# Six down projections in pairs by Strassen's products, with the residual kept in DRAM, and one pooling projection moved ahead of the first convolution

## The chip, the cores and the metric

The kernel runs on the 8 NeuronCores of one Trainium2 chip. Each core takes half of one of four prompts (1024 tokens, and 30 columns of history ahead of them) and 16 of 128 sample sequences of 4 tokens (64 tokens), so it works on 1088 tokens. No core waits for another. The metric is the device time in microseconds of the slowest core. Of a core's engines, TensorE (PE) multiplies, VectorE (DVE) and ScalarE (ACT) work elementwise, GpSimd (POOL) issues the weight loads and does some adds, and SyncE (SP) issues the other transfers. All of them have programs of their own and meet at semaphores.

## What is computed

```
def sq_relu_mlp(h, w_up, w_down):
    a = jax.nn.relu(jnp.einsum('btd,df->btf', h, w_up))
    return jnp.einsum('btf,fd->btd', a * a, w_down)
...
        xp = xp + yp
        xp = xp + sq_relu_mlp(rmsnorm(xp, norm_ffn_g[l]), w_up[l], w_down[l])
...
    y_prompt = rmsnorm(xp, final_norm_g)[:, N_META:]
```

There is one layer, with a model width of 2048 and a hidden width of 8192. Ahead of the MLP stands a mixer: an input projection, a gated depthwise convolution with layer norm (1024 channels), pooling over windows of 2 to 16 tokens (1024 channels), and an output projection. The sum of the input and the mixer's output is the residual, on which the MLP's output is added. Weights are f32 in DRAM and become bf16 as they are loaded; products accumulate in f32.

## The kernel before

Channels lie on the 128 partitions, tokens along the free dimension. One core's work is a chain of stages on TensorE. In the front, the entries of a table `MAIN` set the order in every engine's program: `g`, `a` and `x` are input projections of 128 channels (gate, value, pooling), `cv` a convolution, `ln` a layer norm's two sums, `pm` a pooling matmul. A convolution reads four shifted copies R of the gated values, which SyncE makes with SBUF-to-SBUF transfers (`load_r`, L360 to L364). Then comes the output projection (L611).

The MLP is cut into 8 groups of 1024 hidden channels. A group has an up stage, which makes 8 chunks of 128 hidden channels, squared and in bf16 (the tiles `ATP`), and a down stage, which multiplies them into 16 chunks of 128 output channels. Group 0's up stage and all down stages are plain: one bank of PSUM for each block of 512, 512 and 64 tokens, 8 matmuls each in the down stage (L685), and VectorE adds the bank to the residual `X1`, which lies in SBUF as f32 for the whole time (L1142). The last down stage goes through the tokens in four passes of 320, 288, 256 and 224 (`PASSES`), since the final norm follows pass by pass.

The up stages of groups 1 to 7 use Strassen's seven products (L634) for a 2 x 2 split: of the weights into two output chunks and two halves of the contraction, of the activations into two halves of the contraction and two of the tokens (544 each, `HALF`). A pair of output chunks takes two sub-steps k, each for 272 columns (`SUB`) of both token halves. A sub-step's products m3, m4, m1, m6, m5, m2, m7 are 8 matmuls each, in four banks P, Q, R, S. ACT copies m3 out of P (L880). VectorE then makes `e` (Q plus the copy, L1218), `f` (R plus e, L1221), the sums of the next pair's weight blocks (L1204, L1206, L1208), `g` (e and f minus P and Q, L1227) and `z` (R and S plus g, L1231). ACT takes the middle two quarters from P and Q by itself (L889), applies relu to the outer two (L893) and squares the whole (L898). TensorE waits for the copy ahead of m5, for e ahead of m2, and for f ahead of m7. The five sums of the activations (`T6`, `T7`, `T1` and two in place) are made once, in the down stage of group 0 (L1182 to L1190).

Weights come in blocks of 1 MB in DRAM and 512 KB in SBUF. In the MLP they go round a ring of six places, so a pair's two blocks are issued by GpSimd (L414) when TensorE has left the two of three pairs before. SyncE's queue has nothing to do between the two copies of history behind the output projection (L388, L389) and the outputs at the end (L395).

## Time and profile before

| | us |
|---|---|
| median of 3 runs (lowest to highest) | 1304.44 (1303.56 to 1306.38) |
| the profiled execution | 1302.79 |
| its span on the slowest core | 1301.7 (the others from 1298.3) |
| TensorE busy in it | 1256.2 (97%) |
| VectorE busy | 682.1 (52%) |
| ACT busy | 411.6 (32%) |
| matmuls of L685 (all plain down stages and group 0's up) | 470.4 |
| matmuls of L634 (Strassen's products) | 365.5 |

Times in the profile are of one execution on its slowest core, in microseconds from the span's start unless marked ns. Matmuls overlap at their ends, so their starts tell more than their durations. An engine's idle time costs something only where the chain that ended last runs through it.

### The profile page before, as it was taken

What the parts mean: (1) busy time and instruction counts of PE and PEld (TensorE: products, weight loads), DVE (VectorE), ACT (ScalarE), POOL (GpSimd) and SP (SyncE); (2) the same over time, 40 slices, a digit from 0 to 9 for tenths busy, and PEclk for the clock granted to TensorE, in tenths of its full rate; (3) what the DMA queues carried; (4) which work ended last, traced back from release to release, by engine and by line L of the source; (5) the groups of instructions that cost most, each with busy time, mean ns of one, the idle gap of its engine ahead of it and who ended that gap; (6) DMA issues with size and microseconds to landing.
All of it is one profiled execution on the core that took longest, in us unless ns stands there. A gap on an engine that the chain in (4) does not pass through costs nothing.

```text
span 1301.7 us, 25996 instructions; the slowest of 8 cores (1298.3 to 1301.7 us)
## 1 busy us (share of the span) xinstructions
PE 1256.2 (97%) x9443; PEld 767.1 (59%) x9544; DVE 682.1 (52%) x1085; ACT 411.6 (32%) x698; POOL 159.2 (12%) x236
## 2 busy tenths in 40 slices
PE   4999999999999999999999999999999999999995
PEld 1544545444444446855864784585477468558785
DVE  4657766644435575544534644553464455345356
ACT  4635665463342101400420240041033014103575
POOL 1222021000000000000000000000000000000263
PEclk9999999999999999999999999999999999999998
DMA  9979765597148444444454454354344444444626
GB/s 209 216 140 230 145 141 114 115 283 140 34 71 134 69 78 76 72 82 68 79 82 76 71 87 77 65 85 78 67 81 82 70 76 83 80 67 82 98 82 195
DMA packets 43786, 136.12 MB, mean 105 GB/s; under 512 B 4576, under 2 KB 14944, under 8 KB 43104
## 3 DMA queue, kind: packets, MB, share of 16 engines
q0 software_dynamic: 25488, 89.73, 42.1%
q1 hardware_dynamic: 18176, 44.73, 12.2%
q8 instruction: 81, 1.33, 0.4%
q14 instruction: 41, 0.34, 0.1%
HBM read 201.37 MB, written 12.11 MB: 164 GB/s over the span
## 4 chain that ended last, share of the span: by engine, by line
PE 90%; issue 3%; DVE 2%; DMA 2%; ACT 1%; SPq 1%; DVEq 0%; POOL 0%; ACTq 0%; POOLq 0%
PE psum L685 35%; PE psum L634 28%; PE psum L497 10%; PE psum L611 9%; PE psum L671 4%; PE psum L566 2%; DMA arena<-xs 1%; DMA arena<-w_in 1%; PE psum L590 1%; DMA arena<-arena 0%; DVE arena L1252 0%; DVE arena L1035 0%; DVE arena L1041 0%; DVE arena L951 0%; ACT arena L923 0%
## 5 line engine op out<-in xcount | busy, mean ns | idle before, releaser
L685 PE MATMUL psum<-arena 128*128 128x512 bf16 (+5 forms) x3144 | 470.4, 310 | 4.8 <-ACT arena L732 1.2
L685 PEld LDWEIGHTS psum<-arena 128*128 128x128 bf16 x3200 | 251.9, 98 | 224.4 <-issue 3.5
L634 PE MATMUL psum<-arena 128*128 128x272 bf16 x3136 | 365.5, 279 | 0.9
L634 PEld LDWEIGHTS psum<-arena 128*128 128x128 bf16 x3136 | 305.9, 98 | 58.6 <-issue 2.7
L1142 DVE TENSOR_TENSOR arena<-psum,arena 128x512 f32<-128x512 f32 (+1 forms) x384 | 192.6, 532 | 268.5 <-PE psum L685 215.6
L497 PE MATMUL psum<-arena 128*128 128x512 bf16 (+1 forms) x1046 | 165.4, 318 | 4.8 <-DMA arena<-w_in 1.8
L880 ACT ACTIVATE arena<-psum 128x272 f32<-128x272 f32 x56 | 22.2, 397 | 417.1 <-PE psum L634 401.0
L497 PEld LDWEIGHTS psum<-arena 128*128 128x128 bf16 x1056 | 83.2, 98 | 87.2 <-issue 9.4
L611 PE MATMUL psum<-arena 128*128 128x512 bf16 (+1 forms) x754 | 117.4, 316 | 1.2 <-ACT arena L842 0.4
L889 ACT ACTIVATE arena<-psum 128x544 f32<-128x544 f32 x56 | 34.9, 624 | 201.2 <-DVE arena L1227 201.2
L611 PEld LDWEIGHTS psum<-arena 128*128 128x128 bf16 x768 | 57.6, 98 | 61.0 <-issue 0.5
L414 POOL DMA_DIRECT2D arena<-w_up x64 | 33.8, 529 | 422.8 <-PE psum L685 279.9
L414 POOL DMA_DIRECT2D arena<-w_down x64 | 33.7, 531 | 412.0 <-PE psum L634 250.5
L1227 DVE TENSOR_TENSOR arena<-arena,psum 128x544 f32<-128x544 f32 x56 | 40.4, 722 | 70.1 <-PE psum L634 70.1
L898 ACT ACTIVATE arena<-arena 128x1088 bf16<-128x1088 f32 x56 | 62.2, 1110 | 8.5 <-ACT arena L893 0.4
L671 PE MATMUL psum<-arena 128*128 128x512 bf16 (+1 forms) x376 | 58.9, 316 | 0.4
L951 DVE TENSOR_TENSOR arena<-arena 128x512 f32<-128x512 f32 (+1 forms) x75 | 44.7, 596 | 17.8 <-ACT arena L856 13.2
L1218 DVE TENSOR_TENSOR arena<-psum,arena 128x272 f32<-128x272 f32 x56 | 24.7, 442 | 53.3 <-PE psum L634 53.3
L864 ACT ACTIVATE arena<-arena 128x512 bf16<-128x512 f32 (+1 forms) x48 | 28.4, 591 | 65.6 <-DVE arena L1142 65.6
L1231 DVE TENSOR_TENSOR arena<-psum,arena 128x544 f32<-128x544 f32 x56 | 40.6, 725 | 15.2 <-PE psum L634 15.0
L671 PEld LDWEIGHTS psum<-arena 128*128 128x128 bf16 x384 | 28.9, 98 | 30.9 <-issue 1.1
L478 POOL TENSOR_TENSOR arena<-arena 128x640 f32<-128x640 f32 (+3 forms) x25 | 38.3, 1532 | 27.0 <-ACT arena L917 25.7
(83 smaller groups left out, 840.4 us busy)
## 6 DMA issues: line engine op xcount, KB each, us to landing
arena<-w_up POOLq DMA_DIRECT2D x64, 512.0 KB, 6.3
arena<-w_down POOLq DMA_DIRECT2D x64, 512.0 KB, 7.4
arena<-arena SPq DMA_DIRECT2D x32, 400.0 KB, 7.2
arena<-w_in POOLq DMA_DIRECT2D x24, 512.0 KB, 11.3
arena<-xr SPq DMA_DIRECT2D x4, 2176.0 KB, 14.0
arena<-xs SPq DMA_DIRECT2D x16, 512.0 KB, 11.5
arena<-w_out POOLq DMA_DIRECT2D x16, 512.0 KB, 6.7
y<-arena SPq DMA_DIRECT2D x4, 640.0 KB, 3.2
```

The source lines that it names most:

```text
L414: eng.dma_start(out=RING[SLOT[b]], in_=src).then_inc(s_w[SLOT[b]], 16)
L478: eng.tensor_tensor(out=acc, in0=acc, in1=RR7[SLOT7[(k, i)]][:, :, 0:n], op=ALU.add).then_inc(s_sum7, 1)
L497: ins = eng.matmul(bank(b, n), W16[slot][:, c, :], HT[:, c, c0:c0 + n], start=(c == 0), stop=(c == 15))
L611: ins = eng.matmul(bank(b, n), W16[slot][:, c, :], HC[:, c, c0:c0 + n], start=(first and c == chunks[0]), stop=(last and c == chunks[-1]))
L634: ins = eng.matmul(bank(b, SUB), lhs[:, c, :], rhs[:, c, :], start=(first and c == 0), stop=(c == 7), skip_group_check=not first)
L671: ins = eng.matmul(bank(b, n), W16[slot][:, c, :], H2T[:, c, c0:c0 + n], start=(c == 0), stop=(c == 15))
L685: ins = eng.matmul(bank(b, n), lhs, ATP[f // 2][:, f % 2, c0:c0 + n], start=(f == 0), stop=(f == 7))
L898: eng.activation(out=out, in_=z.rearrange("p (c h) t -> p c h t", c=2), func=AF.Square).then_inc(s_at, 1)
L951: eng.tensor_tensor(out=dst, in0=dst, in1=src, op=ALU.add).then_inc(s_acc, 1)
L1142: eng.tensor_tensor(out=X1[d][:, c0:c0 + n], in0=bank(b, n), in1=X1[d][:, c0:c0 + n], op=ALU.add).then_inc(s_read["dve"], 1)
L1227: eng.tensor_tensor(out=ef, in0=ef, in1=psum[:, bp:bp + 2, 0:SUB], op=ALU.subtract).then_inc(s_read["dve"], 1)
L1231: eng.tensor_tensor(out=z[:, 0:4:3, :], in0=psum[:, br:br + 2, 0:SUB], in1=ef, op=ALU.add).then_inc(s_read["dve"], 1)
```

## The change

Groups 1 to 6 are taken in three pairs m of groups (1 and 2, 3 and 4, 5 and 6). Both up stages of a pair run one after the other and leave 16 chunks of activations, for which four more tiles `ATP` lie where half of the residual lay. Then one down stage contracts over all 2048 hidden channels of the pair by the same seven products as the up stages: 8 pairs of output chunks, 16 sub-steps. The list `PAIR_KIND` holds the new order, 52 pairs in all. The plain down stages of group 0 and group 7 remain.

The five sums of activations, now `U6`, `U7`, `U1` and two in place, are made by VectorE (`a_sum`) for two chunks of either group at a time: two behind the first sub-step of the next up pair and three behind its second, and the last five at the head of the down stage. TensorE opens each down stage with six of eight chunks of the first four products of both first sub-steps (`opening`), for which it waits for 15 sums, and waits for all 20 before the rest.

The residual leaves SBUF behind group 0's down stage, for a tensor `xt` in DRAM, as 16 tiles of two output chunks by 544 tokens. In a down stage SyncE loads one tile for each sub-step into one of six places `XT`, four ahead, and stores it again once VectorE has added the outer and the middle quarters to it. In the last up stage it brings all 16 tiles back, and VectorE waits for all of them before its first add of the last down stage.

In `MAIN` the pooling projection `("x", 6)` now stands ahead of the first convolution, and the gate projection 3 ahead of the first layer norm. GpSimd loads the convolution's fourth history ahead of the weight blocks 9 to 13, behind the wait that stood there.

The diff, cut to its core:

```diff
+PAIR_KIND = [("up", g, i) for m in range(3) for g in (2 * m + 1, 2 * m + 2) for i in range(4)]
+PAIR_KIND = [it for m in range(3) for it in PAIR_KIND[8 * m:8 * m + 8] + [("dn", m, i) for i in range(8)]] + [("up", 7, i) for i in range(4)]
...
-MAIN = [("a", 2), ("x", 7), ("cv", 0), ("x", 6), ("ln", 0), ("g", 3), ("a", 3), ("cv", 1), ("pm", 3), ("g", 4), ("ln", 1),
+MAIN = [("a", 2), ("x", 7), ("x", 6), ("cv", 0), ("g", 3), ("ln", 0), ("a", 3), ("cv", 1), ("pm", 3), ("g", 4), ("ln", 1),
...
+            for i in range(8):
+                eng.wait_ge(s_read["dve"], RANK[("dn", 0, 2 * i + 1, 2)])
+                for s in range(2):
+                    eng.dma_start(out=in_dram(2 * i + s), in_=x_tile(i, s)).then_inc(s_xs, 16)
...
+                def load_xt(n):
+                    r = 16 * m + n
+                    if r >= 6:
+                        eng.wait_ge(s_xo[r % 6], 16 * (r // 6))
+                    eng.dma_start(out=XT[r % 6], in_=xt_d[n].rearrange("p (k t) -> p k t", k=4)).then_inc(s_xl[r % 6], 16)
+
+                def store_xt(n):
+                    r = 16 * m + n
+                    eng.wait_ge(s_read["dve"], RANK[(32 * m + 16 + n, "z")])
+                    eng.dma_start(out=xt_d[n].rearrange("p (k t) -> p k t", k=4), in_=XT[r % 6]).then_inc(s_xo[r % 6], 16)
...
+            eng.wait_ge(s_unit, done((95, "m7")))
+            for n in range(16):
+                eng.dma_start(out=x_tile(n // 2, n % 2), in_=in_dram(n)).then_inc(s_xf, 16)
...
+                if kind == "dn" and i == 0:
+                    eng.wait_ge(s_ta, 20 * g + 15)
+                    opening(0, range(6))
+                    opening(1, range(6))
+                    eng.wait_ge(s_ta, 20 * g + 20)
+                    opening(0, range(6, 8))
+                    closing(0)
+                    opening(1, range(6, 8))
+                    closing(1)
...
+                    if kind == "dn":
+                        r = 16 * g + 2 * i + s
+                        x = XT[r % 6]
+                        eng.wait_ge(s_xl[r % 6], 16 * (r // 6 + 1))
+                        eng.tensor_tensor(out=x[:, 1:3, :], in0=psum[:, bp:bp + 2, 0:SUB], in1=x[:, 1:3, :], op=ALU.add
+                                          ).then_inc(s_read["dve"], 1)
+                        eng.wait_ge(s_read["dve"], RANK[(k, "g")])
+                        eng.tensor_tensor(out=x[:, 0:4:3, :], in0=ef, in1=x[:, 0:4:3, :], op=ALU.add).then_inc(s_read["dve"], 1)
+                        eng.wait_ge(s_unit, done((k, "m7")))
+                        eng.wait_ge(s_read["dve"], RANK[(k, "xe")])
+                        eng.tensor_tensor(out=x[:, 0:4:3, :], in0=psum[:, br:br + 2, 0:SUB], in1=x[:, 0:4:3, :], op=ALU.add
+                                          ).then_inc(s_read["dve"], 1)
+                        continue
...
-                    eng.wait_ge(s_at, 23 + k)
+                    eng.wait_ge(s_at, NTH[k] - 2)
                     eng.tensor_tensor(out=z[:, 0:4:3, :], in0=psum[:, br:br + 2, 0:SUB], in1=ef, op=ALU.add).then_inc(s_read["dve"], 1)
...
+                    if g % 2 == 0 and i > 0:
+                        for n in ((0, 1), (2, 3, 4))[s]:
+                            a_sum(g // 2 - 1, i - 1, n)
...
+            eng.wait_ge(s_xf, 256)
```

In the front, TensorE's rows before, from the pooling projection 7 (L497) over the first convolution (L566) and pooling projection 6 to the layer norm (L573, L575):

```order
L497 MATMUL psum<-arena 128x512 x32
L497 MATMUL psum<-arena 128x94 x16
L566 MATMUL psum<-arena 32x512 x64
L566 MATMUL psum<-arena 32x64 x32
L497 MATMUL psum<-arena 128x512 x32
L497 MATMUL psum<-arena 128x94 x16
L573 MATMUL psum<-arena 128x512
```

The same place now, where L556 is the projections' line, L625 the convolution's and L632 the layer norm's:

```order
L556 MATMUL psum<-arena 128x512 x32
L556 MATMUL psum<-arena 128x94 x16
L556 MATMUL psum<-arena 128x512 x32
L556 MATMUL psum<-arena 128x94 x16
L625 MATMUL psum<-arena 32x512 x64
L625 MATMUL psum<-arena 32x64 x32
L556 MATMUL psum<-arena 128x512 x32
L556 MATMUL psum<-arena 128x94 x16
L632 MATMUL psum<-arena 128x512
```

The convolution has moved behind a second projection, and one projection (the gate's) stands again between it and the layer norm.

VectorE's rows before, in the last sub-step of an up stage and at the head of the plain down stage behind it (f L1221, g L1227, z L1231, then the adds into the residual L1142):

```order
L1221 TENSOR_TENSOR arena<-psum,arena 128x272
L1227 TENSOR_TENSOR arena<-arena,psum 128x544
L1231 TENSOR_TENSOR arena<-psum,arena 128x2x272
L1142 TENSOR_TENSOR arena<-psum,arena 128x512 x2
L1142 TENSOR_TENSOR arena<-psum,arena 128x64
```

VectorE's rows now, from g (L1353) and z (L1370) of the last sub-step of an even up stage to e (L1344) of the down stage; L1321 to L1329 are the sums of activations:

```order
L1353 TENSOR_TENSOR arena<-arena,psum 128x544
L1370 TENSOR_TENSOR arena<-psum,arena 128x2x272
L1325 TENSOR_TENSOR arena<-arena 128x1088
L1327 TENSOR_TENSOR arena<-arena 128x2x544
L1329 TENSOR_TENSOR arena<-arena 128x2x544
L1321 TENSOR_TENSOR arena<-arena 128x1088
L1323 SCALAR_TENSOR_TENSOR arena<-arena 128x1088
L1325 TENSOR_TENSOR arena<-arena 128x1088
L1327 TENSOR_TENSOR arena<-arena 128x2x544
L1329 TENSOR_TENSOR arena<-arena 128x2x544
L1344 TENSOR_TENSOR arena<-psum,arena 128x272
```

The first three sums behind z are the 13th to 15th, for which TensorE waits before its first matmul of the down stage; the other five are the 16th to 20th.

VectorE's rows now for one sub-step in the middle of a down stage (e, f, two weight sums, g, the middle quarters, ef into the tile, z into the tile):

```order
L1344 TENSOR_TENSOR arena<-psum,arena 128x272
L1347 TENSOR_TENSOR arena<-psum,arena 128x272
L1303 TENSOR_TENSOR arena<-arena 128x1024
L1305 TENSOR_TENSOR arena<-arena 128x2048
L1353 TENSOR_TENSOR arena<-arena,psum 128x544
L1358 TENSOR_TENSOR arena<-psum,arena 128x544
L1361 TENSOR_TENSOR arena<-arena 128x2x272
L1364 TENSOR_TENSOR arena<-psum,arena 128x2x272
```

Against an up sub-step there are L1358, which ACT does there (L889 before), and L1361.

## Rows read from the trace of the kernel before

**Rows 1.** The page, chain that ended last, share of the span by engine.

```profile
PE 90%; issue 3%; DVE 2%; DMA 2%; ACT 1%; SPq 1%; DVEq 0%; POOL 0%; ACTq 0%; POOLq 0%
```

**Rows 2.** The chain in order of time, 600 to 730 (start, us, what).

```profile
614.32 1.85 PE psum L634 x16
...
616.29 50.20 PE psum L634 x432
...
666.55 7.75 PE psum L685 x49
...
725.48 1.85 PE psum L634 x16
```

**Rows 3.** VectorE's timeline, last up stage (start, us, instruction, idle before).

```profile
1182.64 0.72 DVE L1227 TENSOR_TENSOR arena<-arena,psum 128x544 f32<-128x544 f32 x1 [1.21 <-PE psum L634]
1183.63 0.72 DVE L1231 TENSOR_TENSOR arena<-psum,arena 128x544 f32<-128x544 f32 x1 [0.27 <-PE psum L634]
1185.42 0.44 DVE L1218 TENSOR_TENSOR arena<-psum,arena 128x272 f32<-128x272 f32 x1 [1.06 <-PE psum L634]
1186.34 0.44 DVE L1221 TENSOR_TENSOR arena<-psum,arena 128x272 f32<-128x272 f32 x1 [0.48 <-PE psum L634]
1186.70 0.68 DVE L1204 TENSOR_TENSOR arena<-arena 128x1024 bf16<-128x1024 bf16 x1
1187.30 1.22 DVE L1206 TENSOR_TENSOR arena<-arena 128x2048 bf16<-128x2048 bf16 x1
...
1221.56 0.72 DVE L1227 TENSOR_TENSOR arena<-arena,psum 128x544 f32<-128x544 f32 x1 [2.34 <-PE psum L634]
1222.55 0.72 DVE L1231 TENSOR_TENSOR arena<-psum,arena 128x544 f32<-128x544 f32 x1 [0.27 <-PE psum L634]
```

**Rows 4.** ACT's timeline behind the same z: relu and square.

```profile
1184.76 0.65 ACT L893 ACTIVATE arena<-arena 128x544 f32<-128x544 f32 x1
1185.55 1.11 ACT L898 ACTIVATE arena<-arena 128x1088 bf16<-128x1088 f32 x1
```

**Rows 5.** Groups by line (busy us, mean ns | idle before): bf16 sums of activations.

```profile
L1184 DVE SCALAR_TENSOR_TENSOR arena<-arena 128x4352 bf16<-128x4352 bf16 x1 | 4.7, 4682 | 0.0
L1188 DVE TENSOR_TENSOR arena<-arena 128x4352 bf16<-128x4352 bf16 x1 | 2.4, 2416 | 0.0
```

**Rows 6.** The chain, 60 to 70: f32 adds that wait for one another.

```profile
63.51 0.70 DVE arena L951
...
64.31 0.70 DVE arena L951
```

**Rows 7.** TensorE's timeline, 60 to 130, at the first convolution.

```profile
66.88 15.32 PE L497 MATMUL psum<-arena 128*128 128x512 bf16 x94
83.72 3.98 PE L566 MATMUL psum<-arena 128*32 128x512 bf16 x96 [1.53 <-DMA arena<-arena]
```

**Rows 8.** Windows: length, busy of five engines, PEclk, DMA share, GB/s written.

```profile
505.00:555.00 50.00, 49.88 (x432) 42.16 (x432) 25.84 (x40) 18.73 (x28) 4.21 (x8) 1.00 0.47 78
277.00:298.00 21.00, 20.84 (x138) 10.28 (x140) 10.02 (x20) 11.17 (x24) 2.11 (x4) 1.00 0.97 272
1292.00:1301.00 9.00, 0.00 (x0) 0.00 (x0) 4.10 (x4) 0.96 (x3) 0.00 (x0) 0.64 0.96 301
```

**Rows 9.** TensorE's timeline: the last up stage begins, the last down stage begins.

```profile
1169.97 16.20 PE L634 MATMUL psum<-arena 128*128 128x272 bf16 x136
...
1222.14 25.39 PE L685 MATMUL psum<-arena 128*128 128x320 bf16 x192
```

**Rows 10.** TensorE's timeline at both ends of the kernel.

```profile
26.40 9.58 PE L497 MATMUL psum<-arena 128*128 128x512 bf16 x32 [1.83 <-DMA arena<-w_in]
...
1290.20 0.99 PE L515 MATMUL psum<-arena 128*128 128x224 f32 x4 [0.67 <-ACT arena L917]
```

**Rows 11.** Windows as in rows 8, behind TensorE's last matmul.

```profile
1290.00:1294.00 4.00, 0.99 (x4) 0.68 (x4) 3.21 (x4) 2.38 (x7) 0.00 (x0) 1.00 0.99 323
1294.00:1297.00 3.00, 0.00 (x0) 0.00 (x0) 2.49 (x3) 0.00 (x0) 0.00 (x0) 0.58 1.02 303
```

More of the change, by code:

```diff
@@ L252, in build @@
             unit(("wo", d, tb), "dve")
-        for g in range(8):
+        for g in (0, 7):
             if g == 0:
@@ L466, in gpsimd_program @@
                     n += 1
[L467 removed]
+                if kind == "cv" and 1 <= j < 5:
                     load_hist(j + 3)
@@ L629, in tensor_program, with product @@
                 out_part(d, tb, weights(BLK_WO + d) if tb == 0 else SLOT[BLK_WO + d], list(range(16)), True, True)
-            def product(k, stage, bank_of, lhs, rhs, first):
+            def product(k, stage, bank_of, lhs, rhs, first, chunks=range(8)):
                 b = BANK[(k, bank_of)]
-                for c in range(8):
-                    ins = eng.matmul(bank(b, SUB), lhs[:, c, :], rhs[:, c, :], start=(first and c == 0), stop=(c == 7),
+                for c in chunks:
+                    ins = eng.matmul(bank(b, SUB), lhs[:, c, :], rhs(c), start=(first and c == 0), stop=(c == 7),
@@ L662, in tensor_program @@
+            for g in (0, 7):
                 if g == 0:
@@ L1247, in scale_out @@
+            for d in range(16):
+                for tb in range(3):
+                    eng.wait_ge(s_read["dve"], RANK[("wo", d, tb)])
+                    mix_add(("dn", 0, d, tb), d, tb)
+                if 2 <= d < 12 and d % 2 == 0:
+                    h_sum(d // 2 - 1)
+                if d >= 13:
+                    weight_sums(0, d - 13)
+            for p in range(NPAIR):
+                strassen_pair(p)
+            eng.wait_ge(s_xf, 256)
             def scale_out(q, k):
```

241 lines of the change are left out of this document (161 added, 80 removed).

## The prediction

> **What bounds the kernel now.** I read the views from the outside in. The chain that ended last is TensorE for 90% [rows 1], so what counts is the time TensorE needs and any wait put in front of it. The same chain in order of time shows the part that changes: one up stage and one plain down stage repeat every 725.48 - 614.32 = 111.16 us [rows 2], with no wait in them. VectorE's timeline gives the pitch of a Strassen sub-step (7 products of 8 matmuls): line L1227 stands at 1182.64 and, six sub-steps later, at 1221.56, so 6.487 us each, 0.927 a product [rows 3]. Eight of them make an up stage of 51.9 us; the rest of the period, 59.3 us, is a plain down stage with its boundaries. DMA is at 0.47 in an up stage [rows 8]: idle room, but not much if something large is added.
>
> **Fewer products.** Three times two plain down stages (2 x 59.3 = 118.5 us) become one Strassen stage of 16 sub-steps (16 x 6.487 = 103.8 us). The matmuls have the form of the up stage (128x272, 8 to a product), so I take its pitch. That is -14.7 us each, **-44.1 us** for three. The contraction of a product in the down stage is again 8 chunks, and the output of a sub-step again 272 columns, so nothing in the shape speaks for another pitch.
>
> **VectorE inside a sub-step.** In an up sub-step VectorE does e and f (0.44 each), the weight sums (0.60 + 1.22 in one, 1.22 in the other), g and z (0.72 each) [rows 3]. A down sub-step adds two operations of the size of g: the PSUM add into the middle of the tile, 0.72, and ef plus the tile, for which the nearest row is an f32 add of 512 in SBUF, 0.70 [rows 6], so 0.74 for 544. The larger of the two sub-steps is then 0.44 + 0.44 + 1.82 + 3 x 0.72 + 0.74 = 5.6 us of 6.49. The sub-steps of the even up groups get five sums of activations per pair: four bf16 adds of 1088 and one scalar_tensor_tensor. By 2416 ns and 4682 ns for 4352 elements [rows 5] plus a fixed part (0.68 for 1024, of which 0.60 stands between its start and the next one's [rows 3]), that is 0.71 and 1.17 each, and since each waits for the one before, another 0.1 (63.51 to 64.31 is 0.80 for an add of 0.70 [rows 6]). A pair then holds 12.1 us in 12.97. The deadline that matters is e: TensorE wants it for its sixth product. The three sums behind z end about 3.8 us into the next sub-step, e at 4.3, and the product would start at 4.63. So this costs nothing, with 0.3 us to spare at six places; if they take 0.2 longer each, it costs up to 2 us in all, which stays in the range. ACT loses work in the down stages.
>
> **The opening of a down stage** is where I expect a new wait. TensorE's first matmul of it waits for 15 sums, and the last three of these stand behind z of the last up sub-step. Sub-steps that begin at 1169.97 end 8 x 6.487 later, at 1221.87; z starts at 1222.55, 0.68 later [rows 3, 9], and takes 0.72. Three sums of 0.80 follow: 3.8 us, and 0.1 for TensorE to go on: 3.9 us idle. Meanwhile ACT's relu and square end about 3.7 us after the sub-step's end (1185.55 + 1.11 is 3.03 after z's start at 1183.63 [rows 3, 4]), so the last five sums run from 3.85 to 8.3. TensorE has 48 matmuls (5.56 us) from 3.9 to 9.5 to cover them, 1.2 us more than needed: no second wait from that. But then the two sub-steps are closed in a hurry. Their first products end only 0.23 us apart, the copy by ACT is late by 0.4 us twice, and e of the second sub-step stands behind weight sums, g, both tile adds and z of the first: by the durations above it ends 7.5 us after the closing starts, and TensorE wants it at 6.4. Together 2.0 us. An opening costs 5.9 us, **+17.7 us** for three. Bounds: if the sums run back to back at 0.64 and half of the closing is absorbed, 4.3 (13 in all); if each sum costs 0.2 more, 7.
>
> **The residual's transfers.** Per down sub-step SyncE loads one tile and stores one (544 KB each) while a weight block of 512 KB lands. From the windows, in time of all 16 engines: a weight block 0.524 MB at 78/0.47 = 166 GB/s, 3.15 us; a load at 272/0.97 = 280 GB/s, 1.99 us; a store at the rate of the outputs at the end, 301/0.96 = 314 GB/s, 1.78 us [rows 8]. The sum is 6.92 us in 6.49: the queues would be 7% over and fall back by 0.43 x 16 = 7 us per stage. A load is issued some 24 us (four sub-steps less the z it follows) before it is used, weight blocks about 20 us ahead, and the up stage behind it, at about half load, clears the rest. So I put no wait there, and 7 us of backlog at the end of the third stage. The spill during the plain down stage adds 16 x 1.78 = 28 us of work in 59 us beside weights at 0.47, and nobody needs it before the second up group writes: nothing. The Trainium skill (HBM Reference, Specifications) gives a core about 358 GB/s of its pair's memory. A sub-step moves 1.05 MB of f32 weights, 0.56 in and 0.56 out, 334 GB/s, so by that page there is no backlog and the sum would be lower by the next term's 2 us; no row here shows reading and writing at such a rate together, and I go by the rows.
>
> **The way back.** The 16 loads start when the last stores have landed, about 3 + 4 + 7 us after the last down stage, and are 16 x 1.99 = 32 us of work; six weight blocks (19 us) are in their way. That makes 65 us at most and about 60 at the likeliest, since some of that work falls in the time before the start. VectorE waits for all 16 before its first add in the last stage. TensorE starts that stage at 51.9 and has eight banks: 64 matmuls of 320 columns, 8.7 us by 25.39 us for 128 of 320 and 64 of 288 [rows 9]. So it wants an add at about 60.6, of which 1.4 is the add and its signal. I take **+2 us**, with 0 and 15 as ends.
>
> **The front.** With the second pooling projection first, TensorE has 7.5 us more work before the first convolution, which now waits 1.53 us for its data [rows 7]. **-1.5 us**; ends -2.5 and +1, as the first layer norm moves behind a gate projection and ACT serves that one's sigmoids first. GpSimd loads the fourth history earlier at a place where it waited anyway: nothing.
>
> **Sum.** 1302.8 (the profiled execution) - 44.1 + 17.7 + 2.0 - 1.5 = 1276.9. The median of the runs is 1.6 above the profiled one: **1278.5 us**.
>
> **Rivals.**
> A. The clock falls at each opening. After its last matmul (1290.20 + 0.99 [rows 10]) TensorE still has the full 2.4 GHz until 1294, and in 1294 to 1297 the mean is 0.58 [rows 11], half of it being 1.2 GHz: the fall came some 3.3 us after. My idle time is 3.9 us. What it costs: at the start of the kernel 32 matmuls of 512 took 9.58 us [rows 10], where the full clock gives 7.0 (25.39 us for 59,392 columns [rows 9] is 0.219 for 512), so 2.6 us are lost per restart: 1278.5 + 3 x 2.6 = **1286.3**. For it: 3.9 is above 3.3. Against: at the end TensorE had been only partly busy before, here it comes out of an unbroken stretch. The Trainium skill (TensorE: Matmul & The Clock Gate, HAM oscillation) tells of kernels in which every wait for data does this. Chance 0.19.
> B. DMA is somewhat worse, 7.5 us of work per sub-step. Still no wait inside the stages (16 us of backlog against 24), but the way back starts 9 us later and is 3 us longer: about +12, **1290**. Chance 0.13.
> C. The other side: reads and writes mixed hold each other up. A stage of 16 sub-steps can fall back by 24 us before a tile is late, so this decides from 6.49 + 24/16 = 8.0 us of work per sub-step on, 16% above the 6.92 of the rows. At 8.7 each of three stages waits 11 us and the way back comes some 20 us later: 1278.5 + 34 + 20 = **1332**, slower than before. For it: two directions at once, on all eight cores, is nothing that the trace has. Against: both rates taken alone are already those of busy queues (0.96 and 0.97). Chance 0.09.
> D. The wait at the opening is small since TensorE finds its sums made: not by the order of VectorE's rows. Only an idle under 2 us would give 1272. Chance 0.05.
> The forecast itself, with its small terms between their ends, 0.54.
>
> **Numbers.** The forecast's own ends are 1271 and 1285. A and B are taken in, which with the upper ends of both together reaches 1297; C and part of D stay out. Range 1269 to 1297. This kernel's runs can tell about 0.2% (2.6 us) from no change. Slower than 1307 is C without its lower edge: 0.07. Between 1302 and 1307 lie that edge and the upper edge of B: 0.04. Faster, the rest: 0.89.
>
> **What would show it.** A pitch of 6.49 us of z in the down stages, and about 104 + 5.9 us from the first to the last matmul of one; an idle of about 3.9 us of TensorE at the first matmul of each, ended by VectorE's sums; the granted clock staying 1.00 there (A: about 0.5 behind it); DMA share near 1.0 in down stages with loads still landing before the add that reads them; the return landing 55 to 65 us after the last down stage; no wait at the first convolution. I am wrong if the adds into the tiles wait for DMA, if TensorE waits for VectorE in the even up groups, or if the last stage starts with a long gap.

## The result and the profile after

| | before, us | after, us |
|---|---|---|
| median of all runs of this study | 1303.86 | 1306.85 |
| the profiled execution's span | 1301.7 | 1305.6 |
| TensorE busy | 1256.2 | 1225.3 |
| VectorE busy | 682.1 | 823.3 |
| start of the output projection | 265.1 | 273.3 |
| start of group 1's up stage | 503.0 | 511.2 |
| start of the last down stage | 1222.1 | 1208.1 |

The ratio of after to before is 1.0022, with an interval of 1.0015 to 1.0030: slower by 0.2%. The forecast was 1278.5 in a range of 1269 to 1297. In the runs of four experiments (`front_only`, `old_front`, `cover`, `tile_waits`) one die was held at a lower clock, so there the slowest of cores 4 to 7, as the median over the runs, is compared with the same of the kernel before (1300.9) and of the changed kernel (1305.2).

The page of the changed kernel, its head and its chain:

```profile
span 1305.6 us, 27170 instructions; the slowest of 8 cores (1297.9 to 1305.6 us)
...
PE 1225.3 (94%) x9875; PEld 860.2 (66%) x9928; DVE 823.3 (63%) x1217; ACT 430.5 (33%) x746; POOL 158.6 (12%) x236
...
PE 81%; DMA 6%; SPq 5%; DVE 4%; issue 3%; ACT 1%; DVEq 0%; ACTq 0%; POOLq 0%
```

TensorE works 31 us less, and that was the point of the change. But its part of the chain fell from 90% [rows 1] to 81%, and DMA and the issuing queue of SyncE have come in. The last three rows of the table place the difference of 3.9 us between the spans: +8.2 by the output projection, -22.3 between the first Strassen stage and the last down stage (696.8 us instead of 719.1), and +18.0 behind that (97.5 instead of 79.6, by the unrounded starts). The steps of the prediction for these parts were -1.5, -26.4 and +2.

What TensorE waited for, by line (us in total, times, longest; L625 is the convolution, L693 Strassen's products, L776 the last down stage):

```profile
PE psum L776 <- DVE arena L1399: 16.6, 2, 16.0
PE psum L586 <- DMA arena<-w_in: 12.5, 1, 12.5
PE psum L693 <- DVE arena L1329: 10.8, 3, 3.8
PE psum L625 <- DMA arena<-arena: 8.6, 1, 8.6
...
PE psum L693 <- DVE arena L1344: 3.9, 4, 1.0
```

The row of L586 is in the front's load of the input and stands in all the kernels. The other four are new or grown, and I take them in order of time.

**The front.** TensorE's timeline of the changed kernel; a bracket is the idle time ahead of the row:

```profile
89.91 3.99 PE L625 MATMUL psum<-arena 128*32 128x512 bf16 x96
...
102.34 7.74 PE L556 MATMUL psum<-arena 128*128 128x512 bf16 x48
118.73 5.44 PE L625 MATMUL psum<-arena 128*32 128x512 bf16 x96 [8.65 <-DMA arena<-arena]
```

The wait of 1.53 us at the first convolution [rows 7] is gone, and one of 8.65 us stands at the second. TensorE was ready for that at 110.08. Its four copies R can be issued only once the first convolution has left R, for there is one set of them. That convolution starts at 83.72 before and 89.91 after, and SyncE's timeline shows the copies that follow, first before, then after:

```profile
72.82 17.81 SPq L364 DMA_DIRECT2D arena<-arena  x8
```

```profile
94.22 36.60 SPq L383 DMA_DIRECT2D arena<-arena  x8
```

The length of such a row runs from its first issue to the end of its last, with the waits in between. Each holds the copies of two convolutions; those for the second convolution are the last four of the row before (issued from 87.8 on) and the first four of the row after (from 94.2 on). The last of them landed at 109.8 and at 118.4. Before, TensorE had three projections between the two convolutions (83.72 to 111.39, 27.7 us) and the copies came 1.6 us early. The projection that moved ahead of the first convolution was part of that cover: 20.2 us are left (89.91 to 110.08), and the copies take 24 (22 before). The clock fell in that wait too: the convolution behind it takes 5.44 us instead of 3.99.

**The openings.** TensorE's and VectorE's timelines around the first of the three (L1329 is the last of the five sums, L1344 is `e`, L1358 the add into the middle of a tile):

```profile
618.98 13.27 PE L693 MATMUL psum<-arena 128*128 128x272 bf16 x96 [3.51 <-DVE arena L1329]
633.19 97.65 PE L693 MATMUL psum<-arena 128*128 128x272 bf16 x840 [0.95 <-DVE arena L1344]
731.87 8.38 PE L693 MATMUL psum<-arena 128*128 128x272 bf16 x71 [1.03 <-DVE arena L1344]
```

```profile
615.71 0.72 DVE L1370 TENSOR_TENSOR arena<-psum,arena 128x544 f32<-128x544 f32 x1 [0.27 <-PE psum L693]
616.35 0.71 DVE L1325 TENSOR_TENSOR arena<-arena 128x1088 bf16<-128x1088 bf16 x1
617.17 0.72 DVE L1327 TENSOR_TENSOR arena<-arena 128x1088 bf16<-128x1088 bf16 x1
618.00 0.72 DVE L1329 TENSOR_TENSOR arena<-arena 128x1088 bf16<-128x1088 bf16 x1
...
699.32 0.72 DVE L1353 TENSOR_TENSOR arena<-arena,psum 128x544 f32<-128x544 f32 x1 [1.21 <-PE psum L693]
...
721.51 0.72 DVE L1358 TENSOR_TENSOR arena<-psum,arena 128x544 f32<-128x544 f32 x1 [2.01 <-DMA arena<-xt]
...
729.19 0.72 DVE L1358 TENSOR_TENSOR arena<-psum,arena 128x544 f32<-128x544 f32 x1 [2.83 <-DMA arena<-xt]
```

The three sums stand behind z, and TensorE starts right behind the third: 3.51, 3.76 and 3.51 us idle at the three openings. Ahead of the second sub-step's sixth product it waits 0.95 us for `e`. Then it works 840 matmuls without a wait. `g` of the last up sub-step started at 614.71 and that of the down stage's twelfth at 699.32, 84.6 us for twelve sub-steps that fill 77.8 at 6.487: an opening costs 6.8 us. At the end of the first down stage two tiles come late, and the second makes TensorE wait 1.03 us; the two later stages show no such row.

The windows of the changed kernel (the last three columns are the granted clock, the DMA share and GB/s) tell of the clock and of the queues:

```profile
619.00:640.00 21.00, 20.05 (x155) 15.73 (x156) 16.13 (x24) 1.19 (x3) 1.05 (x2) 0.92 0.42 71
660.00:680.00 20.00, 20.00 (x175) 16.89 (x174) 15.42 (x24) 1.19 (x3) 1.05 (x2) 1.00 1.00 228
...
1208.00:1220.00 12.00, 8.91 (x66) 6.21 (x64) 0.92 (x2) 2.39 (x3) 0.00 (x0) 1.00 1.03 194
1220.00:1232.00 12.00, 0.00 (x0) 0.00 (x0) 0.10 (x1) 0.00 (x0) 0.00 (x0) 0.53 0.86 244
```

Behind the opening's idle the mean clock is 0.92 for 21 us: 3.4 us at half clock (1.2 instead of 2.4 GHz), 1.7 us of work lost. This is rival A, at two thirds of its price. It came at all three openings of this core, the slowest, but not at all openings of the others: the 96 matmuls of an opening take 11.60 us at the full clock, and they took that at 7 of the 24 openings of the eight cores, 13.27 at 11 and 14.1 to 14.4 at 6, behind idles that were the same within 0.3 us. In the middle of the down stage the DMA engines are full, as computed.

**The way back.** TensorE, VectorE, GpSimd (weight blocks) and SyncE (L434 stores, L449 the return):

```profile
1208.06 8.86 PE L776 MATMUL psum<-arena 128*128 128x320 bf16 x64
1232.88 19.13 PE L776 MATMUL psum<-arena 128*128 128x320 bf16 x128 [15.96 <-DVE arena L1399]
```

```profile
1231.90 3.02 DVE L1399 TENSOR_TENSOR arena<-psum,arena 128x640 f32<-128x640 f32 x4 [22.71 <-DMA arena<-xt]
```

```profile
1165.21 1.05 POOL L473 DMA_DIRECT2D arena<-w_mlp  x2 [11.92 <-PE psum L693]
1178.18 1.05 POOL L473 DMA_DIRECT2D arena<-w_mlp  x2 [11.92 <-PE psum L693]
1191.16 1.05 POOL L473 DMA_DIRECT2D arena<-w_mlp  x2 [11.92 <-PE psum L693]
1204.13 2.12 POOL L473 DMA_DIRECT2D arena<-w_mlp  x4 [11.92 <-PE psum L693]
```

```profile
1139.01 19.78 SPq L434 DMA_DIRECT2D xt<-arena  x4
1166.82 56.24 SPq L449 DMA_DIRECT2D arena<-xt  x16
```

The four stores of the first row are spread by their waits for z, three sub-steps of 6.49 us; the loads have no wait between them, and their own issues are slow. The view of all transfers of `xt` shows it (duration of an issue in ns, lowest, median and highest):

```profile
L434 SPq DMA_DIRECT2D xt<-arena x48: 319/320/668, 632.8 to 1158.5; - x48
L449 SPq DMA_DIRECT2D arena<-xt x16: 579/2204/10892, 1166.8 to 1220.9; - x16
```

The loads start at 1166.8 and VectorE's wait for all 16 ends at 1231.9, 65 us for 8.9 MB. Ten weight blocks are issued from 1165.2 to 1206.3, where I had counted six. TensorE fills its eight banks in 8.86 us and then stands still for 15.96. What follows runs in part at half clock, which is the other 2 us of the 18.

### The profile page after: what moved, and what is told of

Its sections match the earlier page's. It is cut to its first block, busy times and chain, and to the rows that moved or that the text cites. A ratio compares the mean times of both kernels' runs of the same rounds, so it can differ in the third digit from the quotient of the medians.

```text
span 1305.6 us, 27170 instructions; the slowest of 8 cores (1297.9 to 1305.6 us)
## 1 busy us (share of the span) xinstructions
PE 1225.3 (94%) x9875; PEld 860.2 (66%) x9928; DVE 823.3 (63%) x1217; ACT 430.5 (33%) x746; POOL 158.6 (12%) x236
## 3 DMA queue, kind: packets, MB, share of 16 engines
q0 software_dynamic: 25488, 89.73, 44.1%
## 4 chain that ended last, share of the span: by engine, by line
PE 81%; DMA 6%; SPq 5%; DVE 4%; issue 3%; ACT 1%; DVEq 0%; ACTq 0%; POOLq 0%
PE psum L693 48%; PE psum L670 9%; PE psum L556 9%; PE psum L776 8%; PE psum L763 4%; SPq L449 4%; DMA arena<-xs 2%; PE psum L625 2%; DMA arena<-arena 2%; DMA arena<-w_in 1%; DMA arena<-xt 1%; DMA xt<-arena 1%; PE psum L649 1%; DVE arena L1135 1%; DVE arena L1141 0%
## 5 line engine op out<-in xcount | busy, mean ns | idle before, releaser
L693 PE MATMUL psum<-arena 128*128 128x272 bf16 x5824 | 682.2, 280 | 14.8 <-DVE arena L1329 10.8
L693 PEld LDWEIGHTS psum<-arena 128*128 128x128 bf16 x5824 | 571.2, 98 | 125.6 <-issue 18.8
L556 PE MATMUL psum<-arena 128*128 128x512 bf16 (+1 forms) x1046 | 164.5, 316 | 5.8 <-DMA arena<-w_in 2.9
L971 ACT ACTIVATE arena<-psum 128x272 f32<-128x272 f32 x104 | 41.3, 397 | 382.4 <-PE psum L693 350.0
L473 POOL DMA_DIRECT2D arena<-w_mlp x128 | 67.5, 531 | 812.6 <-PE psum L693 634.8
L556 PEld LDWEIGHTS psum<-arena 128*128 128x128 bf16 x1056 | 82.9, 98 | 87.6 <-issue 9.5
L776 PE MATMUL psum<-arena 128*128 128x512 bf16 (+5 forms) x888 | 121.6, 298 | 18.3 <-DVE arena L1399 16.6
L1353 DVE TENSOR_TENSOR arena<-arena,psum 128x544 f32<-128x544 f32 x104 | 74.9, 721 | 81.1 <-PE psum L693 81.1
L776 PEld LDWEIGHTS psum<-arena 128*128 128x128 bf16 x896 | 79.2, 99 | 60.7 <-issue 19.8
L670 PEld LDWEIGHTS psum<-arena 128*128 128x128 bf16 x768 | 57.6, 98 | 61.0 <-issue 0.5
L1242 DVE TENSOR_TENSOR arena<-psum,arena 128x512 f32<-128x512 f32 (+1 forms) x96 | 48.9, 532 | 70.6 <-PE psum L670 52.8
L1344 DVE TENSOR_TENSOR arena<-psum,arena 128x272 f32<-128x272 f32 x104 | 45.7, 440 | 49.3 <-PE psum L693 38.1
L1347 DVE TENSOR_TENSOR arena<-psum,arena 128x272 f32<-128x272 f32 x104 | 46.0, 442 | 42.4 <-PE psum L693 40.0
L1305 DVE TENSOR_TENSOR arena<-arena 128x2048 bf16<-128x2048 bf16 x52 | 63.4, 1219 | 0.0
L1307 DVE TENSOR_TENSOR arena<-arena 128x2048 bf16<-128x2048 bf16 x52 | 63.2, 1216 | 0.0
L1051 DVE TENSOR_TENSOR arena<-arena 128x512 f32<-128x512 f32 (+1 forms) x75 | 44.7, 596 | 17.7 <-ACT arena L947 13.2
L1370 DVE TENSOR_TENSOR arena<-psum,arena 128x544 f32<-128x544 f32 x56 | 40.6, 725 | 15.0 <-PE psum L693 13.4
```

The lines of the kernel that those rows point to most:

```text
L473: eng.dma_start(out=RING[SLOT[b]], in_=src).then_inc(s_w[SLOT[b]], 16)
L556: ins = eng.matmul(bank(b, n), W16[slot][:, c, :], HT[:, c, c0:c0 + n], start=(c == 0), stop=(c == 15))
L670: ins = eng.matmul(bank(b, n), W16[slot][:, c, :], HC[:, c, c0:c0 + n], start=(first and c == chunks[0]), stop=(last and c == chunks[-1]))
L693: ins = eng.matmul(bank(b, SUB), lhs[:, c, :], rhs(c), start=(first and c == 0), stop=(c == 7), skip_group_check=not first)
L776: ins = eng.matmul(bank(b, n), lhs, ATP[f // 2][:, f % 2, c0:c0 + n], start=(f == 0), stop=(f == 7))
L1242: eng.tensor_tensor(out=X1[d][:, c0:c0 + n], in0=bank(b, n), in1=X1[d][:, c0:c0 + n], op=ALU.add).then_inc(s_read["dve"], 1)
```

## Experiments

**One part alone, one part undone.** `front_only` is the kernel before with the new front:

```diff
-MAIN = [("a", 2), ("x", 7), ("cv", 0), ("x", 6), ("ln", 0), ("g", 3), ("a", 3),
+MAIN = [("a", 2), ("x", 7), ("x", 6), ("cv", 0), ("g", 3), ("ln", 0), ("a", 3),
...
-            eng.wait_ge(s_r, 64)
+            load_hist(3)
             for n in range(5):
                 load_w(NR + n)
...
-                if kind == "cv" and j + 3 < 8:
+                if kind == "cv" and 1 <= j < 5:
                     load_hist(j + 3)
```

> The kernel before with only the front's part of the change (order of the first convolution, early history load). Theory P, the lost copy: there is one set R, so the copies for convolution 1 can start only when convolution 0 has read it. Before, they landed about 2.4 us ahead of convolution 1; the new order starts them 6.4 us later and wants them 7.7 us earlier minus the 1.5 us gained. P expects +6 to +10 us against before (about 1312) and a wait of some 8 us of TensorE for the copy. Theory Q, as predicted: the 1.5 us wait at convolution 0 goes and nothing comes: 1302.4; the 8 us in the changed kernel would then come from something behind.

Measured: 1309.2 us against 1300.9, +8.3 (the copies had 1.6 us to spare before, not 2.4), and this wait of TensorE:

```profile
PE psum L566 <- DMA arena<-arena: 7.3, 1, 7.3
```

`old_front` is the changed kernel with that same piece taken back (the diff reversed):

> The changed kernel with the front as before. P: about 8 us below the changed kernel, 1299, no clock fall in the front. Q: 1308, no better than the changed kernel.

Measured: 1294.5 against 1305.2, -10.7. Both say the same: the front is no gain of 1.5 us but a loss of 8 to 11.

`cover` gives TensorE 30 more matmuls, into a bank that is written anew behind them, ahead of each opening's wait:

```diff
                 if kind == "dn" and i == 0:
+                    begin((2 * p, "P"))
+                    for c in range(30):
+                        eng.matmul(bank(BANK[(2 * p, "P")], SUB), W16[x][:, c % 8, :], H2N[:, c % 8, 0:SUB], start=True, stop=True)
                     eng.wait_ge(s_ta, 20 * g + 15)
```

> The changed kernel with 30 extra matmuls of 272 columns (3.5 us, results overwritten) ahead of TensorE's wait for the 15 sums at each of the three openings. Theory C, the clock is part of an opening's price: the granted clock stays 1.00 there, the sums come when they came, and the time falls by 3 x 1.7 = 5 us to 1302. Theory D, the fall costs nothing because the matmuls behind it wait for VectorE anyway: within 1 us of 1307. If the extra matmuls get in the way instead: 1308 to 1310.

Measured: 1298.6, -6.6. The matmuls fill the idle time and shorten nothing, for the products of an opening start as late as without them. What changes is the clock: on cores 4 to 7 the 96 matmuls of an opening take 11.6 us every time, 1.67 less than on the slowest core of the changed kernel, 5.0 us for three. The rest is within what one profile or core differs from another: no late tile shows here, and the wait at the way back is 12.8 to 14.6 us on these cores, where it is 14.3 to 16.7 in the changed kernel.

`tile_waits` gives the return a semaphore for every two tiles, and VectorE waits only for the two that its add reads:

```diff
-                eng.dma_start(out=x_tile(n // 2, n % 2), in_=in_dram(n)).then_inc(s_xf, 16)
+                eng.dma_start(out=x_tile(n // 2, n % 2), in_=in_dram(n)).then_inc(s_xf[n // 2], 16)
...
-            eng.wait_ge(s_xf, 256)
...
+                    if k == 0:
+                        eng.wait_ge(s_xf[i], 32)
```

> The changed kernel with one semaphore for each two tiles of the return, so that VectorE's first add of the last stage waits for the first two tiles only. Theory R, the price is the wait for the last of 16 loads: loads land about 8 us apart per pair of tiles from 1175 on, ahead of most adds; the wait of 16 us shrinks to 0 to 3 us and with it the clock's fall: about 1290. Theory S, the loads as such are too slow for the stage: the wait only moves to later adds, 1303 or more.

Measured: 1288.6, -16.6, and of the wait this is left:

```profile
PE psum L776 <- DVE arena L1400: 1.7, 2, 1.1
```

So nearly all of the 18 us hangs on the one wait for all 16. The first tile of the changed kernel had landed at about 1178, 11.1 us after its issue and 30 us before the stage began.

**The three together.** `combo` joins `old_front`, `cover` and `tile_waits`:

> The changed kernel with all three repairs at once: the old front, the extra matmuls over the three openings, and waits by two tiles for the return. If the three prices are separate, they add up: on undisturbed cores the changed kernel takes 1305.2, and the single repairs gave -10.7, -6.6 and -16.6, so 1271. If they share a part (the clock's falls), it ends at 1278 or more.

Measured: 1276.84 us against 1303.05, ratio 0.9798 (0.9783 to 0.9813), 30.0 below the changed kernel; the three single numbers add up to 33.9, so the result lies between the two expectations, and the clock is at 0.998. The Strassen stages thus do bring what the sum said: -44.1, with three openings of 5.1 us (6.8 less the clock's 1.7) and 1.9 us of waits that are left at the way back, makes -26.9, and -26.2 was measured. The gain had been given back at the front, in the clock at the openings and at the way back.

**Why the front loses.** `front_order_only` changes `MAIN` alone and leaves the fourth history where it was:

> The kernel before with the new order of the front alone; the fourth history is loaded where it was. Theory P (the copies for convolution 1 start 6.4 us later and are wanted 6.2 us earlier): +8, as with both edits. Rival H, the history load ahead of the weight blocks is what crowds the copies: +2 or less.

Measured: 1311.15, ratio 1.0060 (1.0045 to 1.0075), with the wait at the second convolution:

```profile
118.55 6.53 PE L566 MATMUL psum<-arena 128*32 128x512 bf16 x96 [8.78 <-DMA arena<-arena]
```

The history load is not the cause. `wp_late` takes one of the blocks out of the way that GpSimd issues just ahead of the copies (it is `front_only` with the load of `w_pool` moved behind the value projection 3):

```diff
-            eng.dma_start(out=WP, in_=wpool_d.rearrange("p (g k d) -> p g k d", g=4, k=2)).then_inc(s_wp, 16)
...
+                if kind == "a" and j == 3:
+                    eng.dma_start(out=WP, in_=wpool_d.rearrange("p (g k d) -> p g k d", g=4, k=2)).then_inc(s_wp, 16)
```

> The kernel before with the whole front change, and the 512 KB load of the pooling weights moved from the burst of weight blocks (issued around 88) to behind value projection 3. If the copies for convolution 1 are late because they queue with that burst, one block less (3.2 us of all engines) lets them land about 3 us earlier: +5 instead of +8.3 against before. If only their late issue matters, +8.

Measured: 1315.79, ratio 1.0092 (1.0075 to 1.0109). That is +12.7 against before and above both expectations: the wait for the copies stays, and the pooling matmuls get a new one:

```profile
PE psum L567 <- DMA arena<-arena: 8.4, 1, 8.4
...
PE psum L591 <- DMA arena<-w_pool: 3.1, 1, 3.1
```

`half_burst` asks the same with more force: `front_only`, where only half of each of the five weight blocks of that place is loaded.

```diff
+                if NR <= b < NR + 5:
+                    eng.dma_start(out=RING[SLOT[b]][:, 0:1024], in_=src[:, 0:1024]).then_inc(s_w[SLOT[b]], 16)
+                    return
```

> The kernel before with the changed front (order and fourth history), where the five weight blocks 9 to 13, which GpSimd issues at once ahead of the copies for the second convolution, are loaded only by half (output not the reference's; all products run as before). Theory (the copies stand in the DMA queues behind that burst, so they take 21 to 24 us instead of a few): 7.9 us of work less ahead of them, so TensorE's wait at the second convolution falls from about 8.5 us to 0 to 3 and the time from 1311 to 1303 to 1306. Rival (the copies take long by themselves, or for another reason than the burst): the wait stays at 7 to 9 us and the time at 1310 to 1312.

Measured: 1311.80, ratio 1.0070 (1.0048 to 1.0091), with a wait of 9.5 us at the second convolution. The theory that the copies stand behind a burst of that size falls. Its DMA queues in 95 to 103 us, just behind the issue of the copies, and below them those of `front_order_only`, which loads whole blocks, in the same 8 us (packets, MB, share of the 16 engines; q0 carries the weights, q1 the history and the copies):

```profile
q0 software_dynamic: 425, 1.19, 88.3%
q1 hardware_dynamic: 212, 0.37, 14.0%
```

```profile
q0 software_dynamic: 296, 1.09, 87.1%
q1 hardware_dynamic: 168, 0.24, 10.6%
```

The weight queue stays busy in both: what the halved blocks leave is taken by the blocks behind them (1.19 MB against 1.09), and the copies have what is left of the engines. In the next 7 us (103 to 110) the two kernels are alike: 72.9 and 73.3% for the weights, 31.8% for the copies in both, with 284 packets of each queue in `half_burst` and 283 of the weights against 286 of the copies in `front_order_only`. So the queues send packets in equal number there, and one of the weights takes 2.3 times as long. Why most of the copies' bytes move only some 8 us after the issue stays open; most of the 0.24 MB above is a history of 152 KB.

**The openings.** `fewer_sums` leaves out two of the 20 sums ahead of each down stage:

```diff
+                if i == 2 and n >= 3:
+                    return
...
-                    eng.wait_ge(s_ta, 20 * g + 15)
+                    eng.wait_ge(s_ta, 18 * g + 13)
...
-                    eng.wait_ge(s_ta, 20 * g + 20)
+                    eng.wait_ge(s_ta, 18 * g + 18)
```

> The changed kernel without two of the 20 sums of activations of each down stage (those in place for the third two chunks; their products then use the plain values). TensorE's wait at an opening is then for one sum behind z instead of three. Theory V, VectorE's sums behind z set the idle time: it falls from 3.5 to 1.9 us and the clock does not fall: 3 x (1.65 + 1.7) = 10 us less than the changed kernel, 1295 on undisturbed cores. Rival, ACT's square or the weight sums set it: idle unchanged, 1305.

Measured: 1298.92, ratio 0.9969 (0.9958 to 0.9981), 8 us below the changed kernel for 4 us less idle time (TensorE waits 5.9 us for the first sums and 0.9 for the last, instead of 10.8). The clock fell at 6 of 24 openings instead of 17: on six cores at the second, behind 2.2 us idle, and nowhere behind the 1.85 us of the first and the third. `opening` keeps all the sums and changes VectorE's order: one sum ahead of `g` in the second sub-steps, and the next weight sums behind the second sub-step of an opening.

```diff
-                        for part in ((0, 1), (2,))[s]:
+                        for part in (((0, 1), (2,)) if not (kind == "dn" and i == 0) else ((), (0, 1, 2)))[s]:
                             weight_sums(p + 1, part)
+                    if kind == "up" and g % 2 == 0 and i > 0 and s == 1:
+                        a_sum(g // 2 - 1, i - 1, 2)
                     eng.wait_ge(s_unit, done((k, "m2")))
...
-                        for n in ((0, 1), (2, 3, 4))[s]:
+                        for n in ((0, 1), (3, 4))[s]:
```

> The changed kernel with only the order of VectorE's work at the openings altered: one sum ahead of g, and the first sub-step's weight sums behind the second. Nothing is left out or added. Idle at an opening 2.7 instead of 3.5 us, the 1 us wait inside the opening gone: -5.4. If at 2.7 us of idle the clock does not fall, another -5: 1296 to 1302.

Measured: 1299.84, ratio 0.9971 (0.9958 to 0.9983), 7 us below. Its waits and a window over the first opening:

```profile
PE psum L693 <- DVE arena L1329: 8.0, 3, 2.7
```

```profile
615.00:622.00 7.00, 4.32 (x38) 3.44 (x37) 5.59 (x8) 2.39 (x3) 0.00 (x0) 1.00 0.77 110
```

The idle time fell by 2.8 us at the first waits and by 1.2 at the second ones (0.55 us each instead of 0.95), the total by 7. The other 3 us fit the clock: behind this opening's idle of 2.7 us it stayed at 1.00, and over the eight cores it fell at 6 of 24 openings instead of 17.

**The way back and the queues.** `whole_rows` brings the same bytes back in rows of 4352 bytes, four times as long, and leaves out putting them in the order of the last stage:

```diff
-                eng.dma_start(out=x_tile(n // 2, n % 2), in_=in_dram(n)).then_inc(s_xf, 16)
+                eng.dma_start(out=X1[n], in_=xt_d[n]).then_inc(s_xf, 16)
```

> The changed kernel with the 16 loads of the way back landing in whole rows of 4352 bytes instead of four pieces of 1088 (so the residual of the last stage lies in the wrong order, same bytes). Theory B, the way back is bytes in a full queue: last landing and the 16 us wait unchanged, 1306 to 1308. Theory K, the small pieces make it slow: the wait falls by 5 us or more, 1300 or less.

Measured: 1304.42, 2.4 below the changed kernel; the wait was 13.8 us, against 14.3 to 16.7. The short pieces are some 2 us of it at most. `half_weights` loads only half of each of the last ten weight blocks:

```diff
+                if b >= 158:
+                    eng.dma_start(out=RING[SLOT[b]][:, 0:1024], in_=src[:, 0:1024]).then_inc(s_w[SLOT[b]], 16)
+                    return
```

> The changed kernel, where the last ten weight blocks (158 to 167: the last up pair's two and group 7's eight down blocks), which lie in the DMA queues beside the return of the residual, are loaded only by half (the other half of each place in the ring keeps what lay there, so the output isn't the reference's; all products and adds run as before). Theory (the return is late because ten weight blocks, 31 us of work at 3.15 each, share the engines with 32 us of loads and the tail of the last stage, where I had counted six blocks): 15.7 us of work less, so the wait at the first adds of the last stage falls from 16 to 0 to 3 us and the time by 14 to 20 us, to 1287 to 1293. Rival (the return is slow by itself, by its small pieces or by the distance of its issues, and the weights only fill gaps): the wait stays above 10 us and the time within 6 us of 1307.

Measured: 1293.32, ratio 0.9923 (0.9905 to 0.9940), 13.5 us below the changed kernel, and TensorE's timeline has

```profile
1206.30 8.86 PE L779 MATMUL psum<-arena 128*128 128x320 bf16 x64
1220.99 18.93 PE L779 MATMUL psum<-arena 128*128 128x320 bf16 x128 [5.84 <-DVE arena L1402]
```

The wait fell from 16 to 5.8 us by taking away weights alone. That is the theory's cause, but less of it than it gave (0 to 3 us left): 15.7 us of work taken out of the queue took 10.2 us off the wait. What holds the rest is not shown.

`two_ahead` loads the tiles two sub-steps ahead instead of four:

```diff
-                for n in range(4):
+                for n in range(2):
                     load_xt(n)
...
-                    if n + 4 < 16:
-                        load_xt(n + 4)
+                    if n + 2 < 16:
+                        load_xt(n + 2)
```

> The changed kernel with residual tiles loaded two sub-steps ahead instead of four. Theory O, the queues are some 7% over what a down stage's time gives: with about 11 us of lead instead of 24 the first adds of late tiles wait, 3 to 5 us a stage and a later way back, 1316 to 1322. Theory N, the queues have room (a tile lands in 16.7 us only because many are in flight): no wait and 1307.

Measured: 1324.05, ratio 1.0151 (1.0134 to 1.0168), 17 above the changed kernel, with

```profile
PE psum L693 <- DVE arena L1344: 20.4, 17, 3.2
```

where the changed kernel has 3.9 us in four waits; the theory had 3 to 5 us a stage, which is less. A load takes 16.7 us from issue to landing in the median of the changed kernel, longer than two sub-steps (13.0), and the lead of four is what hides it.

**A version that beats both.** `best` is `combo` with 22 covering matmuls, the order of `opening`, and the last four tiles neither stored nor brought back: they are loaded to the places that they have in the last stage, and added to there.

```diff
+                    if m == 2 and n >= 12:
+                        for q in ((2, 3) if n < 14 else (4, 5)):
+                            eng.wait_ge(s_xo[q], 16 * 7)
+                        eng.dma_start(out=x_tile(n // 2, n % 2), in_=in_dram(n)).then_inc(s_xl[r % 6], 16)
+                        return
...
-                    store_xt(n)
+                    if m < 2 or n < 12:
+                        store_xt(n)
...
-            for n in range(16):
+            for n in range(12):
```

> All repairs together: the front as before; 22 extra matmuls over each opening; one of the three sums behind z moved ahead of g, and the weight sums of a down stage's first sub-step moved behind its second; waits by two tiles for the return; and the last four tiles of the third down stage loaded straight to their place for the last stage, so that they are neither stored nor brought back. The three repairs alone gave 1276.8. Expected from the openings 3 x (0.8 + 1) = -5, from the last stage, which still waited 0.7 + 0.9 + 0.5 us, -2: 1270. If the openings' wait turns out to be set by ACT's square once one sum has moved, only -3: 1274.

Measured: 1272.24 us against 1303.85, ratio 0.9770 (0.9748 to 0.9792).

```profile
610.26 11.60 PE L699 MATMUL psum<-arena 128*128 128x272 bf16 x96
622.40 84.63 PE L699 MATMUL psum<-arena 128*128 128x272 bf16 x728 [0.55 <-DVE arena L1353]
708.00 6.65 PE L699 MATMUL psum<-arena 128*128 128x272 bf16 x56 [0.96 <-DVE arena L1353]
717.41 22.80 PE L699 MATMUL psum<-arena 128*128 128x272 bf16 x181 [2.77 <-DVE arena L1353]
...
1195.71 25.39 PE L785 MATMUL psum<-arena 128*128 128x320 bf16 x192
```

The last stage's 192 matmuls take 25.39 us, exactly as before the change [rows 9]. What is left of DMA's lateness is in the first down stage, 0.96 and 2.77 us on this core; on others it stands there or in a later stage, 3.0 us at most in one wait.

## Why the prediction was wrong

**The products** (-44.1) held. 719.1 us before are seven up stages of 51.9 and six plain down stages of 59.3; 696.8 after are seven of 51.9 and three of 103.8, which is 674.7, and 22.1 more. The pitch of 6.49 stands in VectorE's rows.

**The openings** (+17.7) cost some 21 of those 22.1, and the late tile the rest. Place and kind were right: 3.5 to 3.8 us of idle behind three sums for 3.9, and 1.6 for the 2.0 of the closing. The part that was missing is the clock, which the sum put at nothing: 1.7 us each. The step that failed was keeping rival A at 0.19, with the argument that a wait out of an unbroken stretch differs from the one at the end [rows 11]. It doesn't protect the clock: it fell at 17 of 24 openings, at all three of the slowest core, and at none of the 12 that `cover` fills on cores 4 to 7. The price of 2.6, taken from the kernel's start [rows 10], was too high. The Trainium skill (TensorE: Matmul & The Clock Gate, HAM oscillation) tells of kernels in which waits for data do this again and again; the trace agrees on its slowest core, with a clock of 0.5 for 3.4 us behind each of the three, and at 7 of the 24 openings of all cores it stayed at full.

**DMA inside the down stages** (6.92 us of work in 6.49, no wait) was right with about 1 us over: the share is 1.00 in the stage, and only two tiles of 48 came late on this core. A backlog of some 7 us fits `two_ahead`. By the Trainium skill (HBM Reference, Specifications) there would have been none; at full share the queues moved 240 GB/s from 640 to 722 us, where a sub-step of 1.64 MB would need 252, so the measurement decides for the rows here.

**The even up groups** (0) held: there is no wait of TensorE ahead of 615.

**The way back** (+2, ends 0 and 15) was the worst step, 16 us off. Its start was right to 3 us: 10.6 behind the last down stage, which ended at 1208.1 - 51.9 = 1156.2, where I had put 14. Then came two errors. I counted six weight blocks in the way and there are ten, since the ring is filled on through the whole up stage, down to the four at 1204.13. The prices held: ten blocks at 3.15 us and sixteen loads at 1.99 are 63.3 us, and 65.1 were measured. With the start that is a landing 75.7 us behind the last down stage, where I had 60 and a bound of 65; the step down from the bound, because "some of that work falls in the time before the start", no row showed. And I wrote that the first add waits for all 16, but priced it as if being some us late cost only that: the clock fell there too. `half_weights` shows the blocks, `tile_waits` the wait for all.

**The front** (-1.5, ends -2.5 and +1) had the wrong sign: +8.2. The step that failed was to cost the moved projection only where it goes (ahead of the first convolution, where 1.53 us of waiting vanished) and not where it comes from. It had covered the copies of the second convolution, with 1.6 us to spare. The rows that I had taken [rows 7] show only the first convolution. The margin could be read from the kernel before: copies issued from 87.8 on, the last landed at 109.8, wanted at 111.39. `front_order_only` shows the loss by the order alone.

**The sum.** 9.7 us from the front, 4.1 from the openings and the late tile, 16.0 from the way back: 29.8 between the forecast of the span and the span. The chance of 0.89 for faster rested on the products, which were sure, and took the small terms at both ends as small. They weren't: each of the two had a loss of more than its range.

## What to carry to other kernels

When a piece of work is moved, ask what it covered at its old place: list the transfers that run under it, with issue, landing and first use, and take the margin there as the bound of the edit. When data come back ahead of a stage, count every transfer in the queue up to the last byte, whoever issues it, and let each consumer wait for its own piece; that alone was worth 16.6 us here. A wait of TensorE of a few us in full work costs its length and can cost the clock behind it, and here matmuls without use in front of it were cheaper.

## What the runs showed of the hardware

The granted clock of TensorE fell in the idle of 16 us at the way back and stayed at 0.5 into the next matmuls. At the openings the length of the idle alone did not decide. Over the eight cores it fell at 17 of 24 openings of the changed kernel (3.5 to 3.8 us idle), at 6 of 24 of `opening` (2.7 us), and in `fewer_sums` at 6 of 8 with 2.2 us and at none of 16 with 1.85. It fell at no opening of `combo` and `best`, where matmuls stand in front. A fall at an opening cost 1.3 to 2.8 us of work.

The weight blocks, issued by GpSimd and changed from f32 to bf16 on their way, took more of the engines than the SBUF-to-SBUF copies beside them: from 103 to 110 us in `half_burst` both queues sent 284 packets, and the weights had 72.9% of the engines' time against 31.8%.

Issues can be slow while the engines are full: a load of the way back took SyncE 2.2 us to issue in the median and 10.9 at most, 56.2 for the sixteen, where a store of a tile took 0.32 in the median.
